# Gate and up products of the middle FFN steps with the weight tiles stationary, output turned

## What was changed

In the middle steps the weight tiles (128 x 128 of `w_hi` or `w_lo`) become the stationary operand and the turned rows move. `xt_hi` and `xt_lo` become two halves of one tile, so one product of `w_hi` moves 256 rows of the high part and 256 rows of the low part, and fills the two halves of a PSUM bank; a second product moves the 256 high rows against `w_lo` and adds into the first half. The two halves are added afterwards. Gate and up come out with their columns on the partitions, as the down product wants them, so the middle steps have no transposes of the hidden rows (the first step's result and the last step's are still turned). The row scale now lies along the free axis, so TensorE spreads it over the partitions once in a stage by two transposes, and VectorE multiplies by it. The banks and slots and their semaphores are renamed to suit.

```diff
+                def gate_up_turned(pos, step, q):
+
+                    slot, n = unit_count(pos + q)
+                    pe.wait_ge(unit_split[slot], n + 1)
+                    for s in range(2):
+                        if q == 0 and step > 1:
+                            pe.wait_ge((gate_added, up_added)[s], turned_count(block, l, name, step - 1))
+                        elif q == 0 and s:
+                            pe.wait_ge(hidden_ready, hidden_before + 2)
+                        for i in range(2):
+                            out = work[2 * s + i]
+                            for t in range(4):
+                                kt, w = 4 * q + t, slice(t * 512 + s * 256 + i * P, t * 512 + s * 256 + (i + 1) * P)
+                                hi, lo = w_hi[:, (pos + q) % SLOTS, w], w_lo[:, (pos + q) % RAWS, w]
+                                if kt:
+                                    nc.tensor.matmul(out[:, 0:2 * P], lo, xt[:, 0, kt, :], start=False, stop=False)
+                                last = nc.tensor.matmul(out.rearrange("p (a n) -> p a n", a=2), hi, xt[:, :, kt, :],
+                                                        start=kt == 0, stop=kt == kd - 1)
+                                if not kt:
+                                    nc.tensor.matmul(out[:, 0:2 * P], lo, xt[:, 0, kt, :], start=False, stop=False)
+                        last.then_inc(unit_used[slot], 1)
...
+                def turn_scale():
+
+                    pe.wait_ge(rs_ready, norm_count(block, l, "pre_" + name, 1))
+                    for r in range(2):
+                        last = nc.tensor.transpose(acc[2][:, r * P:(r + 1) * P], rs[:, r:r + 1].broadcast_to([P, P]),
+                                                   ident[:, :])
+                    last.then_inc(spread_turned, 1)
...
                 for j in range(steps - 2):
+                    gate_up_turned(u + 2 + 3 * j, j + 1, 0)
+                    if j == 0:
+                        turn_hidden()
+                        turn_scale()
...
+                    gate_up_turned(u + 2 + 3 * j, j + 1, 1)
...
                     for r in range(2):
-                        gate_up_rows(u + 2 + 3 * j, j, 0, r)
-                    if j == 0:
-                        turn_hidden(0)
...
-                    for r in range(2):
-                        gate_up_rows(u + 2 + 3 * j, j, 1, r)
-                    for r in range(2):
-                        down(u + 4 + 3 * j, j, r, 0, j == 0)
-                    turn_hidden(j + 1)
+                        down(u + 4 + 3 * j, j, r, hidden_slot(j), j == 0)
```

ScalarE, in the loop over the middle steps:

```diff
-                    hidden_halves(j)
...
                     split(u + 6 + 3 * j)
-                    for r in range(2):
-                        silu(u, j + 1, r)
+                    copy_part(gate_part, j + 1, 0, gate_copied)
+                    copy_part(up_part, j + 1, 1, up_copied)
+                    silu_turn(j + 1)
                     split(u + 7 + 3 * j)
+                    hidden_high(j + 1)
```

VectorE, in the same loop, with the function that adds the two halves:

```diff
+                def add_parts(dst, part, step, s, copied, added, scaled):
+
+                    n = turned_count(block, l, name, step)
+                    dve.wait_ge(copied, n)
+                    nc.vector.tensor_tensor(dst, wide_work[:, 2 * s:2 * s + 2, 0:2 * P], part, ALU.add).then_inc(added, 1)
+                    dve.wait_ge(added, n)
+                    nc.vector.tensor_tensor(dst, dst, spread.unsqueeze(1).broadcast_to([P, 2, 2 * P]), ALU.mult) \
+                        .then_inc(scaled, 1)
...
-                    hidden_halves(j)
...
                     split(u + 6 + 3 * j)
-                    for r in range(2):
-                        hidden(silus_before, j + 1, r)
+                    add_parts(gate_sum, gate_part, j + 1, 0, gate_copied, gate_added, gate_scaled)
+                    add_parts(up_sum, up_part, j + 1, 1, up_copied, up_added, up_scaled)
+                    hidden_turn(j + 1)
                     split(u + 7 + 3 * j)
+                    hidden_low(j + 1)
```

More of the change, by code:

```diff
@@ L144, in build @@
         h = sb("h", [P, 2, dm])
-        xt_hi = sb("xt_hi", [P, kd, 2 * P], F32R)
-        xt_lo = sb("xt_lo", [P, kd, 2 * P], F32R)
+        xt = sb("xt", [P, 2, kd, 2 * P], F32R)
+        xt_hi, xt_lo = xt[:, 0, :, :], xt[:, 1, :, :]
         yt_hi = sb("yt_hi", [P, kd, 2 * P], F32R)
@@ L172, in build @@
         tmp = field[:, 2048:4096].rearrange("p (i n) -> p i n", i=4)
+        gate_sum = field[:, 6144:6656].rearrange("p (i n) -> p i n", i=2)
+        up_sum = field[:, 6656:7168].rearrange("p (i n) -> p i n", i=2)
+        act_t = field[:, 7168:7680].rearrange("p (i n) -> p i n", i=2)
+        hid_t = field[:, 7680:8192].rearrange("p (i n) -> p i n", i=2)
+        spread = field[:, 8192:8448]
+        gate_part = field[:, 8448:8960].rearrange("p (i n) -> p i n", i=2)
+        up_part = field[:, 8960:9472].rearrange("p (i n) -> p i n", i=2)
         band = blk[:, 0:512].rearrange("p (r k) -> p r k", r=2)
@@ L181, in build @@
         rel_bias = blk[:, 1536:5632].rearrange("p (h k) -> p h k", h=16)
-        work = [ctx.enter_context(nc.psum_tensor(f"work{i}", [P, 512], F32)) for i in range(4)]
+        wide_work = ctx.enter_context(nc.psum_tensor("work", [P, 4, 512], F32))
+        work = [wide_work[:, i, :] for i in range(4)]
         acc = [ctx.enter_context(nc.psum_tensor(f"acc{i}", [P, 512], F32)) for i in range(4)]
@@ L302, in build @@
         hidden_ready = sem("hidden_ready")
+        spread_turned = sem("spread_turned")
+        spread_ready = sem("spread_ready")
+        gate_copied = sem("gate_copied")
+        up_copied = sem("up_copied")
+        gate_added = sem("gate_added")
+        gate_scaled = sem("gate_scaled")
+        up_added = sem("up_added")
+        up_scaled = sem("up_scaled")
+        silu_turned = sem("silu_turned")
+        hidden_made = sem("hidden_made")
         hidden_turned = sem("hidden_turned")
@@ L381, in chunk_count, with ffn_index, turned_count, hidden_slot @@
             return pair, n * 2 + (r + 1)
+        def ffn_index(block, l, name):
+            return 2 * (depth * block + l) + (name == "f2")
+        def turned_count(block, l, name, step):
+            return (steps - 2) * ffn_index(block, l, name) + step
+        def hidden_slot(step):
+            return 0 if step % 2 else 2
         def events(block, l, per, k):
@@ L738, in ffn, with gate_up_rows @@
                 u = first_unit[block, l, name]
-                hidden_before = ffn_count(block, l, name, 2 * steps)
+                hidden_before = ffn_count(block, l, name, 4)
                 steps_before = ffn_count(block, l, name, steps + 1)
-                def gate_up_rows(pos, j, q, r):
+                def gate_up_turned(pos, step, q):
[18 more added lines that the diff above has]
+                        last.then_inc(unit_used[slot], 1)
+                def gate_up_rows(pos, q, r):
                     slot, n = unit_count(pos + q)
@@ L746, in gate_up_rows, with turn_hidden @@
                     if q == 0:
-                        pe.wait_ge(hidden_ready, hidden_before + (j * 2 + (r + 1)))
+                        pe.wait_ge(up_added, turned_count(block, l, name, steps - 2))
                     for t in range(4):
                         kt = 4 * q + t
-                        last = product(xt_hi, xt_lo, kt, r, pos + q, t * 512, 512, work[2 + r][:, :],
+                        last = product(xt_hi, xt_lo, kt, r, pos + q, t * 512, 512, work[2 + r],
                                        kt == 0, kt == kd - 1)
                     last.then_inc(unit_used[slot], 1)
-                def turn_hidden(j):
-                    pe.wait_ge(hidden_ready, hidden_before + (j * 2 + 2))
-                    transposes(0, hid, 0).then_inc(hidden_turned, 1)
+                def turn_hidden():
+                    pe.wait_ge(hidden_ready, hidden_before + 2)
+                    for t in range(2):
+                        for r in range(2):
+                            last = nc.tensor.transpose(acc[3][:, (2 * t + r) * P:(2 * t + r + 1) * P],
+                                                       hid[:, r, t * P:(t + 1) * P], ident[:, :])
+                    last.then_inc(hidden_turned, 1)
+                def turn_scale():
+                    pe.wait_ge(rs_ready, norm_count(block, l, "pre_" + name, 1))
+                    for r in range(2):
+                        last = nc.tensor.transpose(acc[2][:, r * P:(r + 1) * P], rs[:, r:r + 1].broadcast_to([P, P]),
+                                                   ident[:, :])
+                    last.then_inc(spread_turned, 1)
                 def turn_hidden_row(j, r):
-                    pe.wait_ge(hidden_ready, hidden_before + (j * 2 + (r + 1)))
+                    pe.wait_ge(hidden_ready, hidden_before + (2 + (r + 1)))
                     if r == 0:
@@ L793, in ffn @@
                 for j in range(steps - 2):
-                    for r in range(2):
```

(96 more changed lines are left out.)

## The computation

```python
D_MODEL, SEQ, DEPTH, D_FF = 1024, 256, 2, 2816

def rms_norm(x, g):
    y = x32 * lax.rsqrt(jnp.mean(x32 * x32, axis=-1, keepdims=True) + EPS)
    return (y * g.astype(jnp.float32)).astype(x.dtype)

def swiglu(u, w1, w3, w2):
    return (jax.nn.silu(u @ w1) * (u @ w3)) @ w2

h = h + 0.5 * swiglu(rms_norm(h, ffn1_norm[l]), ffn1_w1[l], ffn1_w3[l], ffn1_w2[l])
```

## The kernel as it stood

| what | value |
|---|---|
| median of three runs | 2511.69 us |
| span of the profiled execution | 2510.1 us |
| TensorE (PE) busy | 2497.7 us, 100%, 12066 instructions |
| weight loads (PEld) busy | 2074.8 us, 83% |
| VectorE (DVE) busy | 1482.2 us, 59% |
| ScalarE (ACT) busy | 1275.4 us, 51% |
| DMA engines, mean traffic | 183 GB/s |
| longest groups of waits of PE | 3.3, 1.4, 1.0 and 0.9 us in the whole span |
| granted TensorE clock, all slices | 9 tenths or more |
| four transposes of the hidden rows, two steps in a row, start at | 2364.01 and 2380.80 us |

### Its profile

How to read it: one execution, slowest core, us unless ns; L and a number is a source line. 1 busy time by engine, 2 the same in 40 slices (tenths; PEclk the granted TensorE clock), 3 DMA queues, 4 the chain that set the end, 5 groups by cost and what they waited for, 6 DMA issues and landing times. The chain is left out here.

```text
span 2510.1 us, 29863 instructions
## 1 busy us (share of the span) xinstructions
PE 2497.7 (100%) x12066; PEld 2074.8 (83%) x12066; DVE 1482.2 (59%) x1610; ACT 1275.4 (51%) x1695; POOL 98.8 (4%) x128
## 2 busy tenths in 40 slices
PE   9999999999999999999999999999999999999999
PEld 7888888888888888788888888888888888888887
DVE  5445764554456654654557686654654666687554
ACT  5445654454356544544566664544544567554543
POOL 0000000000000000000000020000000100020000
PEclk9999999999999999999999999999999999999999
DMA  7775455555654555666654544555655644544653
GB/s 249 209 244 175 151 185 185 189 181 193 221 181 151 182 187 184 201 223 192 205 168 141 178 160 147 187 188 178 203 188 195 201 151 151 177 150 159 196 189 118
DMA packets 310168, 459.07 MB, mean 183 GB/s; under 512 B 18272, under 2 KB 208016, under 8 KB 309776
## 3 DMA queue, kind: packets, MB, share of 16 engines
q1 hardware_dynamic: 307280, 452.90, 55.3%
q10 hardware_dynamic: 2752, 4.26, 0.7%
HBM read 452.91 MB, written 4.19 MB: 182 GB/s over the span
## 5 line engine op out<-in xcount | busy, mean ns | idle before, releaser
L1721 DVE TENSOR_TENSOR w_lo<-raw,w_hi 128x2048 fp32r<-128x2048 f32 (+1 forms) x416 | 949.0, 2284 | 629.9 <-ACT w_hi L1240 629.4
L1240 ACT CAST w_hi<-raw 128x2048 fp32r<-128x2048 f32 (+1 forms) x416 | 789.9, 1905 | 370.9 <-PE work L676 174.4
L676 PE MATMUL work<-w_hi,xt_hi 128*128 128x512 f32 x1408 | 557.6, 396 | 3.3 <-DVE xt_lo L1752 3.3
L676 PE MATMUL work<-w_hi,xt_lo 128*128 128x512 f32 x1408 | 549.6, 390 | 0.0
L676 PE MATMUL work<-w_lo,xt_hi 128*128 128x512 f32 x1408 | 549.1, 390 | 0.0
L676 PE MATMUL acc<-w_hi,yt_hi 128*128 128x512 f32 x1088 | 428.2, 394 | 0.0
L676 PE MATMUL acc<-w_hi,yt_lo 128*128 128x512 f32 x1088 | 424.1, 390 | 0.0
L676 PE MATMUL acc<-w_lo,yt_hi 128*128 128x512 f32 x1088 | 423.5, 389 | 0.0
L676 PE MATMUL acc<-w_hi,xt_hi 128*128 128x512 f32 (+2 forms) x864 | 336.3, 389 | 0.0
L676 PE MATMUL acc<-w_hi,xt_lo 128*128 128x512 f32 (+2 forms) x864 | 330.4, 382 | 0.0
L676 PE MATMUL acc<-w_lo,xt_hi 128*128 128x512 f32 (+2 forms) x864 | 329.9, 382 | 0.0
(11 more groups left out here) (176 smaller groups left out, 1600.1 us busy)
## 6 DMA issues: line engine op xcount, KB each, us to landing
raw<-ffn_w_dram SPq DMA_DIRECT2D x262, 512.0 KB, 4.4
raw<-w_in_dram SPq DMA_DIRECT2D x208, 512.0 KB, 4.5
raw<-w_ffn_in_dram SPq DMA_DIRECT2D x176, 512.0 KB, 4.8
raw<-w_ffn_out_dram SPq DMA_DIRECT2D x88, 512.0 KB, 4.4
raw<-w_branch_dram SPq DMA_DIRECT2D x48, 512.0 KB, 4.4
raw<-w_out_dram SPq DMA_DIRECT2D x32, 512.0 KB, 4.1
bias<-b_gate_dram SPq DMA_DIRECT2D x10, 512.0 KB, 6.8
raw<-w_branch_pool_dram SPq DMA_DIRECT2D x8, 512.0 KB, 4.1
```

The source lines that it names most:

```text
L676: last = nc.tensor.matmul(out, x[:, kt, k], y, start=start and n == 0, stop=stop and n == 2)
L1240: nc.scalar.copy(w_hi[:, slot, 0:n], raw[:, at, 0:n]).then_inc(hi_split[slot], 1)
L1721: nc.vector.tensor_tensor(w_lo[:, at, 0:n], raw[:, at, 0:n], w_hi[:, slot, 0:n].bitcast(F32), ALU.subtract).then_inc(unit_split[slot], 1)
```

## Timing with the edit

Change in run time: -0.16%.

The changed kernel takes 2507.56 us (median of 20 runs, 2507.02 to 2508.39) against 2511.67 us before. The ratio is 0.9984, with a 95% interval of 0.9978 to 0.9990: 4.1 us less, where 15 were forecast.

A forecast was written before the change was run, and what follows sets the result against it. TensorE was taken as the bound. A gain of about 0.24 us a step, 17 us over 72 steps, less some 2 us for spreading the scales, gave 2511.7 - 15 = 2496.7 us; predicted 2497 us, range 2488 to 2510.

The forecast's parts named there:

- The step that failed: Middle-step gate and up products: four of 512 columns and four of 256 cost 1.38 us a slice against 1.36, about 0.2 us a step.
- The turning of the hidden rows: Four transposes removed in each of 9 steps of 8 FFN stages: gaps between products put their cost at about 0.45 us a step.
- The two transposes a stage that spread the scales: Added on TensorE once in each stage to spread the row scales; they give back some 2 us of the gain.
- No new wait: The new chain runs beside TensorE; VectorE's work rises from about 8.5 to 11 us a step without holding TensorE up.
- The way to the other side: Short products don't hide whole-tile loads: 188 ns instead of 120, 2,304 of them add 157 us, near 2654 us; slower 0.11.
- no change: Whole kernel: the outcome that its time stays the same as before, given a chance of 0.07.

## Afterwards

### Why the prediction was right in direction and wrong in size

**Main cause.** The change trades two costs of TensorE, and the second was forecast at half its price. In the middle steps it removes four transposes a step, and it turns six products of 512 columns into four of 512 and four of 256 that alternate. The first half alone, tried by leaving these transposes out of the kernel before, saved 34.2 us. The second half alone, tried in the kernel before by cutting in two one of every three long products of gate and up in the middle steps, cost 29.8 us where the forecast has 15. The difference is 4.4 us of gain; 4.1 were measured (2511.67 to 2507.56 us). The traces agree: a middle step takes 16.73 us in the changed kernel and 16.32 in the kernel before without the transposes, and 72 times 0.41 is 30 us.

**The step that failed.** The prediction put the alternating pair at 0.226 + 0.120 = 0.346 us, taking the long product's pace from a run of long products and the short one's from a run of short products. In the change a pair takes 0.353 us where the two alternate (16 pairs in 5.64 us of the trace). The long product is what was mis-sized: between two short ones it takes 0.236 us to the next start and not 0.226, while the short one takes 0.117, slightly less than forecast. Against three long products (0.680 us) two pairs are then 0.026 us dearer, not 0.012 to 0.014; over 1,152 such exchanges that is 30 us and not 15. This is a term of the sum that was mis-sized, and it took most of the forecast gain. It belongs to the alternation and not to the other things that came with the change: with rows stationary and weights moving, as before, the mixed lengths had the same 0.353 us; with the two pieces of the moving operand laid beside each other the time stayed at 2507.6 us; and with the same products in the order long, short, short, long the kernel took 2498.2 us. Nor is it the traffic of other engines or transfers, which would vary: in the changed kernel's trace each of the 64 intervals between the starts of a middle step's gate and up products is the same, within 1 ns, in all 64 steps looked at (steps 2 to 9 of the 8 stages).

**The turning of the hidden rows.** The prediction read 0.45 us a step, 32 us, from two long gaps between starts. 34.2 us were measured. Right, because the gap behind the transposes (0.31 us to the second product) was counted as well as the transposes; the next three products, 0.235 us apart and not 0.227, are most of what was missed.

**The two transposes a stage that spread the scales.** Forecast at 2 us. No run leaves them out, but the trace of the changed kernel shows them, behind the four transposes of the first step's hidden rows:

```profile
352.96 0.60 PE L811 MATMUL acc<-ident,field 128*128 128x128 f32 x4
353.40 0.38 PE L819 MATMUL acc<-ident,rs 128*128 128x128 f32 x2
353.54 0.36 PE L787 MATMUL work<-xt,w_lo 128*128 128x256 f32 x1
```

From the first of the six to the next product it is 0.58 us; with four transposes alone, in the kernel before, it was 0.36. So the two cost 0.22 us a stage, some 1.7 us in all: right. The three terms then sum to 34.2 - 29.8 - 1.7 = 2.7 us, which agrees with the 4.1 within the intervals of the two runs (some 4 us to either side).

**No new wait.** VectorE was forecast to rise by 2.5 us a step, 180 us in all, and rose by 172.5 us (1482.2 to 1654.7). TensorE's four largest groups of waits are 3.7, 1.4, 1.3 and 1.1 us, against 3.3, 1.4, 1.0 and 0.9 before. Right.

**The way to the other side.** It was that a load recorded at 188 ns would stand bare in each short product, for 157 us. Nothing of that size happened. The loss does come with the alternation, but it is a tenth of the size, 0.007 us a pair over the forecast, and it shows behind the long product and not in the short one. Two kernels left out half of one product's weight tile in 1,536 of the 2,304 pairs: with the long product's tile halved the kernel took 2491.0 us, with the short product's 2496.3. In part of each step such pairs take 0.340 us, the columns' time alone. So the width of the tiles has a part in the loss. The Trainium skill, "TensorE: Matmul & The Clock Gate", section "LDWEIGHTS (loading the stationary operand)", gives a load's time as its columns divided by 1.2, in ns; worked out from that, as an estimate, 107 ns for 128 columns and 53 for 64. The records here agree in the difference: 188 ns for 128 columns, 134 for 64. By that rule a full load just fits into a short product of 113 ns, and only the long product's load, which runs there, could be late; but halving the short product's load lessened the loss too, so the rule alone doesn't explain it. Whether load or write makes it stays open.

**The range.** The time lies inside 2488 to 2510 us, but the likeliest case, 2497, was 10.6 us off. The gain of 0.16% is clear of noise (0.10 to 0.22%), yet nearer to no change, to which I gave 0.07, than to the 0.6% that were forecast. The sum is a difference of two terms of some 30 us; an error of 2% in the pace of 2,304 pairs is 16 us there. That the direction came out right was in part luck: the forecast's 32 us for the turning and 2 for the scales, with the measured 29.8 for the mixed lengths, leave less than 1 us of gain.

### What to carry to other kernels

The pace of a mixed stream isn't the sum of the paces that its parts have in runs of their own: before trading transposes for more and shorter products, time the very order that the kernel will issue, or leave room in the range for some 2% on the mixed products. If long and short products have to be mixed, put like beside like (long, short, short, long): here that alone was worth 9.3 us, more than twice what the change brought, and the kernel with both is 13.4 us faster than the one before. And when a gain is the difference of two like terms, give each its own error before adding them.

### What the runs showed of the hardware

- With the granted clock at 0.999, in a stream of long products of float32r, 512 columns take 0.2267 us (18 in 4.08 us). In the stretches where a halved tile brings the pair to 0.340 us, the short product takes half of that, 0.113. The Trainium skill, "TensorE: Matmul & The Clock Gate", section "Back-to-back issue gap", gives N / 2.4 + 2.5 ns as the gap of an isolated product at full clock; as an estimate that is 216 and 109 ns. The measured 227 and 113 decide here.
- Short products in a run of their own, each with a full tile, take 0.120 us (19 in 2.28 us). Alternating with long ones they take 0.117, and the long ones 0.236.
- The same two products, with full tiles, take 0.353 us when they alternate and 0.349 us in the order long, short, short, long.
- A mixed run slows what comes after it: five long products behind it are 0.230 us apart on average before the pace is 0.227 again. The kernel before shows the like behind its four transposes, where the second product starts 0.31 us after the first and the next three are 0.235 us apart.
- Transposes of 128 x 128 in a row start 0.11 us apart: two more of them cost 0.22 us.
- Halving the stationary tile of either product of the pair takes part of the loss away, with the same number of instructions: 0.344 and 0.346 us a pair over a middle step, against 0.352.
